# New planner constants, the first modulation sums preferred, and small buffers taken in pairs, in a two-layer hybrid diffusion backbone on eight cores

### Which function is being tuned?

```python
mod = silu(c) @ w_ada[l] + b_ada[l]          # 6 vectors of 1024: shift, scale, gate, twice
h = rms_norm(x, g_pre_mix[l]) * (1 + sc1) + sh1      # same for the context tokens
q, k, v, cv, cgt, sb, scg, su = split(h @ w_in, SPLITS)
a = latent_window_attention(rope(q), rope(k), v, kc, vc, sink)  # band of 128 keys each side, all context keys, a sink
cf = silu(layer_norm(dwconv31(cv * sigmoid(cgt)) + b))           # conformer branch
s = sb * dwconv3(scg * su)                                       # short convolution
y = concat(rms_norm(a), rms_norm(cf), rms_norm(s)) @ w_out
x = x + gt1 * rms_norm(y, g_post_mix[l])
h = rms_norm(x, g_pre_ffn[l]) * (1 + sc2) + sh2
x = x + gt2 * rms_norm(conv_ffn(h, w_up, w_ffn_dw, w_down), g_post_ffn[l])
```

### What does the change do?

The set of steps is the same (5767 of them), and SP's order does not change at all. Five things differ in how the list is made:

1. the chain of each of the first four modulation sums gets rank -3.0 (it had 0), so that it is chosen ahead of the rest;
2. a transfer that shares the wire with the other queue is estimated longer, and a fixed time (`SETTLE`) is added after each landing, 1.5 for POOL's and 0.2 for SP's;
3. `LAG` grows by 4% for every engine;
4. 15 of the ranks get other values;
5. `gsq` of a pair of channels, and `hb` likewise, ask for both small buffers at the first step of the pair and not one by one.

```diff
-LAG = {"PE": 0.3232, "ACT": 0.202, "DVE": 0.1919, "POOL": 0.2525, "SP": 0.202}
+LAG = {"PE": 0.3361, "ACT": 0.2101, "DVE": 0.1996, "POOL": 0.2626, "SP": 0.2101}
...
-RANK = {"ht": 0.0, "rope": 0.0, "conf norm": 0.1, "values": 0.0, "exps": 0.0, "residual": 0.12, "norm": -0.12, "finish": -0.14,
+RANK = {"ht": 0.0, "rope": 0.0, "conf norm": 0.16, "values": 0.08, "exps": 0.08, "residual": -0.06, "norm": 0.0,
...
-                shared = max(0.0, min(wire[other] - begin, 2 * landing[0])) / 2
-                wire[engine] = t = begin + landing[0] + shared
-                wire[other] += 0.8 * shared
+                shared = max(0.0, min(wire[other] - begin, (3 if engine == "SP" else 1) * landing[0]))
+                wire[engine] = t = begin + landing[0] + shared * (0.67 if engine == "SP" else 0.4)
+                wire[other] += shared * (0.43 if engine == "SP" else 0.3)
+                t += SETTLE[engine]
...
-            spawn(ada_first_block(blk))
+            spawn(ada_first_block(blk), -3.0)
...
+            elif ci == 0:
+                tbs = [turns("tb", 3), turns("tb", 3)]
+                yield "DVE", [("zc", l, T, ch), hold("tmpb", tbs[0]), hold("tmpb", tbs[1])]
+                tb_frees = [take("tmpb", tbs[i], "gmm", l, T, ch + i) for i in range(2)]
+                tb, tb_free = tbs[0], tb_frees[0]
             else:
-                tb = turns("tb", 3)
-                key = ("tmpb", tb)
-                yield "DVE", [("zc", l, T, ch), hold(*key)]
-                tb_free = take(*key, "gmm", l, T, ch)
+                yield "DVE", [("zc", l, T, ch)]
+                tb, tb_free = tbs[1], tb_frees[1]
```

More of the change, by code:

```diff
@@ L151, in dve @@
     return 0.08 + n / 960
+SETTLE = {"POOL": 1.5, "SP": 0.2}
 LATE = ("win", 0, 0, 7)
-RANK = {"ht": 0.0, "rope": 0.0, "conf norm": 0.1, "values": 0.0, "exps": 0.0, "residual": 0.12, "norm": -0.12, "finish": -0.14,
-        "tail ht": -0.18, "transposes": 0.0, "scores": 0.0, "conf": -0.01, "short": 0.28, "tail": -0.08, "late": -0.46,
-        "next": 0.1, "up": 0.48, "gated": 0.53}
+RANK = {"ht": 0.0, "rope": 0.0, "conf norm": 0.16, "values": 0.08, "exps": 0.08, "residual": -0.06, "norm": 0.0,
+        "finish": -0.14, "tail ht": -0.12, "transposes": 0.0, "scores": 0.0, "conf": 0.0, "short": 0.0, "tail": -0.01,
+        "late": -0.35, "next": 0.0, "up": 0.64, "gated": 0.09}
 def packed(gid):
@@ L562, in conf_norm @@
         hb = [turns("tb", 3), turns("tb", 3)]
-        hb_free = [None, None]
         for cc in range(2):
-            yield "DVE", [("cvb", l, T, cc), hold("tmpb", hb[cc])]
-            step("hb", ("DVE", 1.1, ("hb", l, T, cc)), l=l, T=T, cc=cc, hb=hb[cc], hb_free=take("tmpb", hb[cc], "var", l, T))
+            yield "DVE", [("cvb", l, T, cc)] + ([] if cc else [hold("tmpb", hb[0]), hold("tmpb", hb[1])])
+            if cc == 0:
+                hb_free = [take("tmpb", hb[i], "var", l, T) for i in range(2)]
+            step("hb", ("DVE", 1.1, ("hb", l, T, cc)), l=l, T=T, cc=cc, hb=hb[cc], hb_free=hb_free[cc])
         yield "PE", [("hb", l, T, 1), hold("ps", 6)]
```

### What does the profiler show before the change?

The page is one execution under the profiler, slowest core; times in us unless marked ns, Lnnn a source line. Parts: engine busy times, 40 slices in busy tenths (PEclk is TensorE's granted clock), DMA queues, the critical chain, the costliest instruction groups (busy, mean ns, idle before and its releaser), DMA issues.

```text
span 1952.1 us, 34577 instructions; the slowest of 8 cores (1928.8 to 1952.1 us)
## 1 busy us (share of the span) xinstructions
PE 1780.3 (91%) x11290; PEld 916.7 (47%) x11290; DVE 1122.3 (57%) x2228; ACT 976.5 (50%) x1767; POOL 623.8 (32%) x616
## 2 busy tenths in 40 slices
PE   1697999898799999999999899989979999999997
PEld 1353444444355554555644444344434655445543
DVE  2432456556678862599922433656557988148841
ACT  2531366878565542555532422678776655125531
POOL 1122223224444433333333121222135443334423
PEclk9799999999899999999999899999989999999999
DMA  9659636545566632334322533131124864335512
GB/s 187 154 91 145 136 60 147 105 102 143 129 139 111 113 72 96 108 66 67 54 76 96 134 63 55 27 99 61 55 98 94 172 114 76 106 120 89 87 47 84
DMA packets 51822, 194.12 MB, mean 99 GB/s; under 512 B 6592, under 2 KB 6976, under 8 KB 50112
## 3 DMA queue, kind: packets, MB, share of 16 engines
q0 software_dynamic: 27648, 106.05, 33.2%
q1 hardware_dynamic: 24000, 85.87, 12.6%
HBM read 262.25 MB, written 35.68 MB: 153 GB/s over the span
## 4 chain that ended last, share of the span: by engine, by line
PE 73%; DVE 7%; DMA 6%; ACT 6%; issue 5%; POOL 1%; DVEq 0%; POOLq 0%; ACTq 0%; SPq 0%
PE psf L1017 72%; DVE BIG L1346 5%; ACT BIG L1190 4%; DMA BIG<-wada 3%; DMA XT<-x 2%; PE psf L1039 1%; ACT HT L1190 1%; ACT TMP L1190 1%; DMA XT<-xs_scratch 1%; POOL STAT L1555 1%; DVE TMP L1346 0%; DMA BIG<-win 0%; DMA ESC<-sink 0%; ACT XN L1190 0%; DVE BIG L1538 0%
## 5 line engine op out<-in xcount | busy, mean ns | idle before, releaser
L1017 PE MATMUL psf<-HT,BIG 128*128 128x386 bf16 (+5 forms) x4960 | 900.9, 342 | 28.4 <-ACT HT L1190 14.4
L1017 PE MATMUL psf<-BIG 128*128 128x512 bf16 (+8 forms) x3590 | 719.6, 366 | 55.8 <-ACT BIG L1190 28.8
L1017 PEld LDWEIGHTS psf<-HT,BIG 128*128 128x128 bf16 x4960 | 482.9, 98 | 425.1 <-issue 47.5
L1346 DVE SCALAR_TENSOR_TENSOR BIG<-psf,VEC,BIG 128x384 f32<-128x384 f32 (+5 forms) x968 | 580.9, 626 | 64.7 <-ACT BIG L1190 28.6
L1017 PEld LDWEIGHTS psf<-BIG 128*128 128x128 bf16 (+2 forms) x3590 | 303.3, 100 | 450.1 <-issue 158.6
L1190 ACT ACTIVATE BIG<-psf,VEC 128x384 f32<-128x384 f32 (+2 forms) x484 | 284.0, 588 | 270.2 <-PE psf L1017 266.9
L1190 ACT ACTIVATE TMP<-psf 128x512 f32<-128x512 f32 (+1 forms) x156 | 92.3, 592 | 340.4 <-PE psf L1017 336.5
L1644 POOL TENSOR_TENSOR BIG<-BIG 128x1152 bf16<-128x1152 bf16 (+1 forms) x88 | 197.1, 2240 | 165.2 <-DVE BIG L1346 165.2
L1555 POOL TENSOR_TENSOR STAT<-STAT,NHALF 128x1 f32<-128x1 f32 x138 | 88.8, 644 | 490.6 <-DVE STAT L1343 490.2
L1190 ACT ACTIVATE BIG<-psf 128x512 bf16<-128x512 f32 (+2 forms) x362 | 197.3, 587 | 76.2 <-PE psf L1017 74.5
L1620 POOL TENSOR_TENSOR XT<-XT,TMP 128x512 f32<-128x512 f32 x136 | 174.3, 1302 | 64.9 <-DVE TMP L1346 64.7
(11 more groups left out here) (79 smaller groups left out, 997.8 us busy)
## 6 DMA issues: line engine op xcount, KB each, us to landing
BIG<-wup POOLq DMA_DIRECT2D x88, 512.0 KB, 5.3
xs_scratch<-XT SPq DMA_DIRECT2D x52, 512.0 KB, 2.6
XT<-xs_scratch SPq DMA_DIRECT2D x51, 512.0 KB, 3.8
BIG<-wada POOLq DMA_DIRECT2D x40, 512.0 KB, 7.3
XT<-x SPq DMA_DIRECT2D x32, 512.0 KB, 6.5
BIG<-win POOLq DMA_DIRECT2D x32, 512.0 KB, 6.0
BIG<-wdn POOLq DMA_DIRECT2D x22, 512.0 KB, 5.4
out<-XT SPq DMA_DIRECT2D x16, 512.0 KB, 2.7
```

What stands on the lines that cost most here:

```text
L1017: return pe.matmul(out, lhsT, rhs, start=start, stop=stop, skip_group_check=True)
L1346: return dve.scalar_tensor_tensor(out=out, in0=in0, scalar=s, in1=in1, op0=op0, op1=op1)
```

### What were the times without the change?

| | |
|---|---|
| time, median of 3 runs | 2012.12 us (1952.69 to 2042.73) |
| profiled execution, own time | 1953.61 us |
| its span, slowest core (core 4) | 1952.1 us |
| spans of the 8 cores | 1928.8 to 1952.1 us |
| mean granted clock of PE, core 4 | 0.971 |
| PE busy | 1780.3 us (91%) |
| chain that ended last | PE 73%, DVE 7%, DMA 6%, ACT 6%, issue 5% |

### What was predicted before the run?

PE was taken as the bound, busy 1780.3 of 1952.1 us, leaving 171.8 us idle to win from. 1953.6 - 4.5 - 3.5 - 4 = 1941.6, forecast as 1942 us; range 1925 to 2012, likeliest case 1934 to 1948.

### Faster or slower?

The kernel now needs 0.69% less time.

The changed kernel takes 1939.42 us (median of 5 runs, 1938.19 to 1940.04); the kernel before took 1952.8 in the runs beside it. The ratio is 0.9931, with an interval of 0.9918 to 0.9944. A second set of runs on another chip gave 0.9927 (0.9905 to 0.9950). So the change wins 13.4 us where 12 were forecast. The profiled execution took 1938.19 us. Two of the five runs of the kernel before, 2012.12 and 2042.73, are of a slower kind that most kernels here show now and then, and such runs stand in no ratio.

The account below looks back on a forecast made before the run.

Parts of the forecast that it names:

- The opening, -4.5: Kernel start: fourth modulation sum and first projections run earlier, second group's projections follow; -4.5 us, bounds -1.8 to -6.
- swallowed by the token tiles: Rival at the kernel start: tiles 8 and 9 come 2.7 us later, later sums gain nothing; 1950 us, chance 0.15.
- The later sums, -3.5: Projections, 130 to 215 us: fewer modulation blocks queue ahead of projection blocks; -3.5 us, bounds 0 and -10.7.
- The check that I named: From 125 to 260 us, PE's modulation-block waits fall from 10.7 to about 7 us, queue still over 90% busy.
- The end of the first mixer, -4: Around layer 1's sinks load: PE's 3.66 us norm wait goes, a 3.35 us wait moves; -4 us, bounds +2 and -7.
- The rest, 0 with 8 to each side: Other new ranks, mainly values trailing their scores by more packs in the attention: 0, with 8 us to each side.
- The slower rival: Attention: six exponential buffers hold ACT, costing PE 17.5 us (1959) or 35 us (1977); chance 0.09 for 1955 to 1980.
- The rival in which the waits halve: Attention: more lookahead removes half of PE's 28.8 us of waits for exponentials; 1927 us, chance 0.12.
- the scatter: Whole kernel: runs scatter as those shown, median 1.030 over the lower end, giving 2000 us; chance 0.20 for 1985 to 2030.

Follow-up runs that it names:

- the run with the opening alone: Kernel before, with the new model of a shared transfer used only for the first 60 us of the estimate: 1.0003 (0.9969 to 1.0038).
- the run with less data: Kernel before, loading only a quarter of each of layer 0's last 14 modulation blocks (results not the reference's): 0.9939 (0.9904 to 0.9974).
- The moved instruction alone: Kernel before, own order, with ScalarE's exponential of layer 1's sinks placed 22 steps later: 0.9940 (0.9907 to 0.9973).

### Why the prediction came out right, and which steps did not

The forecast was 1942 (-12), and 1939.4 was measured (-13.4). The sum was right to 2.6 us; its terms were not. By the traces the first two gave about 3 us at most in place of 8, the third 7.3 in place of 4, and the rest 2.5 in place of 0. That the errors cancel is luck.

**The opening, -4.5.** The fourth sum (45.34), the first projection (50.98) and the second group's transposes (67.42) came where forecast (44.9, 51, 67.5). The step that failed is the next one: the second projections were put at 71.5 and start at 73.02. The transposes of that group are split over three tiles (64.63, 67.42, 69.80) and HT copies stand between them, so transposes to projections takes 5.6 us and not the 4.0 that I had allowed; it was 4.72 before. That leaves about 3.0 against core 4 of before. But core 3 of the kernel before shows how little this says:

```profile
73.39 13.67 PE L1017 MATMUL psf<-HT,BIG 128*128 128x512 bf16 x64 [1.36 <-DVE HT L1343]
```

Core 3 of the changed kernel starts them at 73.02. Over the eight cores they start at 73.4 to 76.0 before (median 74.4) and at 71.4 to 73.4 now (72.6). That is 1.9 us, and the run with the opening alone gives 1.0003. So the rival "swallowed by the token tiles" describes the opening better than my term. And I had put the term on the rank -3.0; the runs with and without it show no worth of the rank.

**The later sums, -3.5.** The check that I named was met: waits of 7.3 us against 10.7, at a queue that is busy for 97.1% of the stretch (the earlier trace rows had 96.0%). That the queue sets the pace was right, as the run with less data shows. The size that reached the end of the projections is 1.4 us in the two traces of one chip and core, inside my bounds of 0 and -10.7, and less than the 5.8 by which the cores of one execution differ there. The rate which the Trainium skill gives in "DMA: Bandwidth & Descriptors", section "Bandwidth" (341 GB/s for 1 MB, one core streaming), was again not seen: the stretch moves 144 GB/s at a share of 0.98.

**The end of the first mixer, -4.** The right place, and mis-sized. Two errors. I wrote that ACT's wait of some 6 us would stay and only its victims would move; it is gone. I had taken the load's 9.0 us as given, and had not looked at what stands ahead of it in POOL's list: three blocks of w_up then, one now, and the load takes 2.4 us. Over the kernels tried it takes 7.3 to 10.2 us on every core of the five that issue two of the blocks some 2 us ahead of it and the third right ahead, and 1.5 to 5.1 on every core of the others. No run moved these blocks alone, so that they are the cause is read from the traces and not tested. And I priced a wait at its own length: 3.66 plus something further on. The moved instruction alone measured 11.7 us (interval 5 to 18), and in the changed kernel the stretch from the first residual to layer 1 gives 7.3. My bound of -7 was too near: I left out what PE's clock does after an idle stretch, though the 5.21 us for 16 matmuls stood in the earlier trace rows.

**The rest, 0 with 8 to each side.** It is made of -5.0 in the first attention, +6.2 in layer 1's mixer, +0.6 ahead of that and -4.3 behind it, so -2.5 in the two traces of one chip and core, inside my 8 to each side and for no reason that I had. The first is in part clock (0.96 against 0.89), the second in part PE's waits for ACT's TMP copies, which come with the new ranks. No run tests either of them apart, and the last was not looked into.

**The slower rival**, ACT held by the buffers of exponentials, did not come at its price: the waits are 30.9 against 28.8, and with the ranks alone 29.3. With the new waits for TMP copies PE waits 9.4 us more for ACT, about half of the 17.5 named. The rival in which the waits halve is refuted, and the scatter did not come: the five runs of the changed kernel lie within 1.9 us.

What no forecast term held: the parts only work together. The wire model alone costs 32 us, the ranks alone 4, the pairs alone change nothing in the time that can be told (beside the new wire model they, or the rank, are worth some 16), and the whole wins 13.

### What carries over to other kernels?

Look in each in-order engine's list for an instruction that waits on a transfer and that nothing near needs; moving that one instruction gave 0.6% here, about as much as a new table, new costs and new buffer rules together. Price a wait of PE at its length plus what the matmuls behind it lose in clock. When the estimates of a planner are changed, test the parts apart and together: the new estimate with the old ranks was 32 us slower, and gains found apart did not add, in part because two edits removed the same wait. When an engine waits for a small load, look at what was issued ahead of it, on the other queue too.

### What had not been expected of the hardware

The same 16 matmuls of 512 columns take 3.61 us in some places and 4.98 to 5.30 in others; the slow ones stand right behind idle time of PE (waits of 3.20, 3.44, 3.66, 3.35, 2.50 and 5.31 us in the rows above), and where the stretch was read its granted clock is 0.91. Not each wait does it: 3.61 also stands behind a wait of 3.52, and in the kernel with the moved exponential the same tile takes 5.30 behind 2.50 on core 4 and 3.61 behind 2.54 on core 3.

A load of 4 KB took 7.4 to 10.2 us on the eight cores of the kernel before, with three blocks of 512 KB issued on the other queue in the 2 us ahead of it, and 1.6 to 2.4 on those of the changed kernel, with one.

The eight cores, all with the same list, differ by 23 us within one execution of the kernel before (1928.8 to 1952.1) and by 6 to 14 within the five of the changed kernel. So a trace of one core set beside that of another core, or of another execution, misleads by more than the terms of this prediction.
